# One ring of three PSUM banks for the transposed weights, the transposed outputs and the projection's groups of an attention phase

**Profiler page.** How to read it: one execution, slowest core, us unless ns; L and a number is a source line. 1 busy time by engine, 2 the same in 40 slices (tenths; PEclk the granted TensorE clock), 3 DMA queues, 4 the chain that set the end, 5 groups by cost and what they waited for, 6 DMA issues and landing times. The chain is left out here.

```text
span 4019.0 us, 65469 instructions; the slowest of 8 cores (3974.7 to 4019.0 us)
## 1 busy us (share of the span) xinstructions
PE 3498.3 (87%) x21560; PEld 1736.3 (43%) x21560; DVE 1719.2 (43%) x2861; ACT 1383.1 (34%) x2607; POOL 659.4 (16%) x890
## 2 busy tenths in 40 slices
PE   1687988888599999999997899656769999999999
PEld 0343554544244444444444444224534444444444
DVE  0364666655333333342322444355634443434332
ACT  0264766666212111211111688524621221222121
POOL 1332222200000000000000777314100000000000
PEclk9888999998799999999998999755779999999999
DMA  8265535518746453654455444563553544355432
GB/s 190 69 135 89 88 73 88 100 47 273 226 134 168 132 157 105 166 154 140 113 142 162 167 132 132 156 223 108 163 187 91 157 133 135 97 139 157 122 103 80
DMA packets 530287, 545.79 MB, mean 136 GB/s; under 512 B 20731, under 2 KB 471675, under 8 KB 520652
## 3 DMA queue, kind: packets, MB, share of 16 engines
q1 hardware_dynamic: 524924, 490.71, 40.4%
q0 software_dynamic: 5040, 50.89, 8.4%
HBM read 514.72 MB, written 120.75 MB: 158 GB/s over the span
## 5 line engine op out<-in xcount | busy, mean ns | idle before, releaser
L82 PE MATMUL pb<-t 128*128 128x512 bf16 (+2 forms) x10288 | 2166.1, 368 | 153.9 <-issue 28.6
L82 PEld LDWEIGHTS pb<-t 128*128 128x128 bf16 x10288 | 975.6, 99 | 1260.0 <-issue 275.5
L1149 ACT ACTIVATE t<-pb 128x512 f32<-128x512 f32 (+1 forms) x374 | 218.4, 584 | 1395.6 <-PE pb L82 1395.6
L1111 PE MATMUL pb<-t 128*128 128x512 bf16 x2904 | 629.6, 379 | 0.0
L1213 DVE TENSOR_TENSOR t<-t,pb 128x512 bf16<-128x512 f32 (+1 forms) x374 | 250.8, 670 | 834.1 <-PE pb L82 834.1
L1111 PEld LDWEIGHTS pb<-t 128*128 128x128 bf16 x2904 | 284.1, 98 | 342.4
L1169 DVE TENSOR_TENSOR t<-pb,t 128x512 f32<-128x512 f32 x264 | 182.4, 691 | 544.0 <-PE pb L1111 426.3
L802 DVE CUSTOM_DVE_ANT_0 t<-pb,t 128x832 f32<-128x832 f32 (+2 forms) x272 | 266.2, 979 | 213.5 <-PE pb L582 178.7
L678 ACT ACTIVATE t<-t 128x832 bf16<-128x832 f32 (+2 forms) x272 | 260.0, 956 | 37.0 <-DVE t L802 33.7
L596 PE MATMUL pb<-ident_b,t 128*128 128x128 bf16 (+1 forms) x1792 | 178.4, 228 | 41.1 <-ACT t L686 33.3
L686 ACT COPY t<-pb 128x896 bf16<-128x896 bf16 (+2 forms) x136 | 116.9, 859 | 269.8 <-PE pb L596 249.2
(11 more groups left out here) (151 smaller groups left out, 3025.6 us busy)
## 6 DMA issues: line engine op xcount, KB each, us to landing
t<-WG SPq DMA_DIRECT2D x374, 512.0 KB, 6.0
t<-ada_w SPq DMA_DIRECT2D x48, 1024.0 KB, 12.0
t<-XS SPq DMA_DIRECT2D x66, 512.0 KB, 6.3
t<-x SPq DMA_DIRECT2D x64, 512.0 KB, 7.4
XS<-t SPq DMA_DIRECT2D x34, 512.0 KB, 2.7
t<-nab SPq DMA_DIRECT2D x40, 416.0 KB, 12.2
out<-t SPq DMA_DIRECT2D x32, 512.0 KB, 2.7
WG<-ffn_wg POOLq DMA_DIRECT2D x16, 704.0 KB, 12.2
```

The source lines that it names most:

```text
L82: r = pe.matmul(out, lhsT=ls[i], rhs=rs[i], start=(i == 0), stop=(i == n - 1))
L1111: r = e.matmul(o, lhsT=aT[:, jj, b * 128:(b + 1) * 128], rhs=down(jj, 1)[:, 0, hf * 512:hf * 512 + 512], start=(jj == 0), stop=(jj == NJ - 1))
L1149: e.activation(out=sgs[g % 2][:, :n], in_=bank(K, 2 * (g % 2))[:, :n], func=AF.Silu).then_inc(*s_sg.up())
```

**Starting point.**

| | before |
|---|---|
| time, median of 3 runs | 4008.89 us (4002.96 to 4516.92) |
| profiled execution | 4020.69 us; span of its slowest core 4019.0 us |
| TensorE busy over the span | 3498.3 us, 87% |
| VectorE, ScalarE busy | 1719.2 us (43%), 1383.1 us (34%) |
| attention's main part, 420 to 820 us | TensorE busy 355 of 400 us, granted clock 0.97 to 0.98 |
| its last 48 units, 905 to 1030 us | TensorE busy 102 of 125 us, granted clock 0.81 |

**Task.**

```python
p = h @ w_in
a_out = chunk_token_mlp(p[..., :O_NA_Q], sgu_norm_w, sgu_w, sgu_b)
...
s_nb = jnp.einsum('bqhd,bwkhd->bhqwk', qr, kb).astype(jnp.float32) * scale + bias[None].astype(jnp.float32)
...
s_cx = jnp.einsum('bqhd,bchd->bhqc', qr, k_ctx).astype(jnp.float32) * scale
p = jax.nn.softmax(jnp.concatenate([s_nb, s_cx], axis=-1), axis=-1).astype(v.dtype)
...
return jnp.einsum('bhqwk,bwkhd->bqhd', p_nb, vb) + jnp.einsum('bhqc,bchd->bqhd', p_cx, v_ctx)
```

**Modification.** The private bank 5 of the transposed weights is dropped. Transposed weights, transposed outputs and the other groups draw banks from one ring, 5, 6, 7 (5 and 6 from step 224 on), in the order in which TensorE fills them; each taker waits until the last occupant of its bank has been evacuated. Lists built ahead (`where`, `place`, `ptplace`, `nth`) give each group its bank and its count on `s_mm`. The transposes now always work on 128 weights each, so the weights' buffers grow from 832 to 896 columns, and the last 64 are zeroed once.

```diff
-        pvb, ptb = bank(K, 4), bank(K, 5).bitcast(BF16)
+        pvb = bank(K, 4)
...
+        def seated():
+            where.append(5 + len(freed) % (3 if s < END else 2))
 
         def takes(kind, *_):
+            seated()
+            place[kind, tally[kind]] = len(freed)
             tally[kind] += 1
             freed.append((by[kind], tally[kind]))
+        s = 0
         front(takes)
         for s in range(NU + 5):
             if s == END:
                 R0 = len(freed)
             turned(s, lambda n: takes("o"))
             beside(s, takes)
...
+            if 0 <= s - 2 < NU:
+                seated()
+                ptplace[s - 2] = len(freed)
+                freed.append(last_evp(s - 2))
...
         def rot(r):
-
-            return bank(K, 6 + r % 2 if r < R0 else 6)
+            return bank(K, where[r])
...
                 r = state[0]
                 state[0] += 1
-                for d in (r - 2, r - 1):
-                    if d >= 0 and rot(d) is not None and (6 + d % 2 if d < R0 else 6) == (6 + r % 2 if r < R0 else 6):
-                        sem, n = freed[d]
-                        e.wait_ge(*sem.at(n))
+                before = [d for d in range(max(0, r - 3), r) if where[d] == where[r]]
+                if before:
+                    sem, n = freed[before[-1]]
+                    e.wait_ge(*sem.at(n))
+                elif r < 3:
+                    e.wait_ge(*s_z.at(3))
                 return rot(r)
...
             def turnp(u):
                 nk = na_span(u // 8)[1] + 256
                 e.wait_ge(*s_ex.at(u + 1))
-                if u:
-                    sem, c = last_evp(u - 1)
-                    e.wait_ge(*sem.at(c))
-                else:
-                    e.wait_ge(*s_z.at(1))
+                if u == 0:
+                    e.wait_ge(*s_z.at(6))
+                o = group().bitcast(BF16)
                 for c in range(0, nk, 128):
-                    m = min(128, nk - c)
-                    r = e.transpose(out=ptb[0:m, c:c + 128], in_=Ps[u % 3][:, c:c + m], identity=K.ident_bf[:, :])
+                    r = e.transpose(out=o[:, c:c + 128], in_=Ps[u % 3][:, c:c + 128], identity=K.ident_bf[:, :])
                 r.then_inc(*s_tp.up())
```

More of the change, by code:

```diff
@@ L239, in phaseM0 @@
         gts, aos = p.bufs(2, [128, 512], F32), p.bufs(3, [128, 4, 128], BF16)
-        tms, nmx, Ps, pTs = p.bufs(3, [128, 832], F32), p.buf([128, 64], F32), p.bufs(3, [128, 832], BF16), p.bufs(3, [128, 896], BF16)
+        tms, nmx, Ps, pTs = p.bufs(3, [128, 832], F32), p.buf([128, 64], F32), p.bufs(3, [128, 896], BF16), p.bufs(3, [128, 896], BF16)
         sums, rcs, otok, bos = p.buf([128, 34, 8], F32), p.buf([128, 34, 8], F32), p.bufs(2, [128, 512], BF16), p.bufs(2, [128, 4, 128], BF16)
@@ L293, in ahead, with last_evp @@
                 f(blk0(w + 3) + (i - 17) // 3)
+        def last_evp(u):
+            return (s_pd, u // 2 + 1) if u % 2 else (s_pa, u // 2 + 1)
         by = {"h": s_h, "q": s_q, "k": s_k, "v": s_v, "u": s_u, "g": s_g, "a": s_ga, "o": s_ot}
-        freed, tally = [], dict.fromkeys(by, 0)
+        freed, tally, place, ptplace, where = [], dict.fromkeys(by, 0), {}, {}, []
+        def seated():
+            where.append(5 + len(freed) % (3 if s < END else 2))
         def takes(kind, *_):
+            seated()
+            place[kind, tally[kind]] = len(freed)
             tally[kind] += 1
             freed.append((by[kind], tally[kind]))
+        s = 0
         front(takes)
@@ L307, in phaseM0 @@
             beside(s, takes)
[L308 to L312, removed]
+            if 0 <= s - 2 < NU:
+                seated()
+                ptplace[s - 2] = len(freed)
+                freed.append(last_evp(s - 2))
+        nth = {}
+        for r in range(len(freed)):
+            nth[r] = sum(1 for c in range(r + 1) if freed[c][0] not in (s_pa, s_pd))
         def rot(r):
-            return bank(K, 6 + r % 2 if r < R0 else 6)
+            return bank(K, where[r])
         def nth_of(kind, ti, i):
             return 4 * ti + i if kind in "qku" else blk0(ti) + i
-        def last_evp(u):
-            return (s_pd, u // 2 + 1) if u % 2 else (s_pa, u // 2 + 1)
         def sync(e):
@@ L441, in shift @@
                 if n >= 4:
-                    e.wait_ge(*s_mm.at(place["h", n - 4] + 1))
+                    e.wait_ge(*s_mm.at(nth[place["h", n - 4]]))
                 e.tensor_tensor(out=hbs[n % 4][:, :], in0=tA[:, :], in1=Bb[:, :], op=ALU.add).then_inc(*s_hb.up())
@@ L546, in mod @@
                     else:
-                        for sem, n in freed[R0 - 2:R0]:
-                            e.wait_ge(*sem.at(n))
+                        sem, n = freed[max(r for r in range(R0) if where[r] == 7)]
+                        e.wait_ge(*sem.at(n))
                 e.wait_ge(*s_aw[q % 3].landed(q // 3 + 1))
@@ L646, in evac @@
                     dst = qr[:, i, c:c + 512] if ti else qx[:, i, :]
-                    e.wait_ge(*s_mm.at(r + 1))
+                    e.wait_ge(*s_mm.at(nth[r]))
                     e.mul(out=dst, in_=src[:, tk], mul=0.125).then_inc(*s_q.up())
@@ L685, in evp @@
                     e.wait_ge(*s_pv.at(u - 2))
-                e.copy(out=pTs[u % 3][:, :nc_], in_=ptb[:, :nc_]).then_inc(*s_pa.up())
+                e.copy(out=pTs[u % 3][:, :nc_], in_=rot(ptplace[u]).bitcast(BF16)[:, :nc_]).then_inc(*s_pa.up())
             def evo(n):
                 r = place["o", n]
-                e.wait_ge(*s_mm.at(r + 1))
+                e.wait_ge(*s_mm.at(nth[r]))
                 if n >= 2:
@@ L740, in evac @@
                     if i == 0 and ti:
-                        e.wait_ge(*s_mm.at(place["g", blk0(ti) - 1] + 1))
-                    e.wait_ge(*s_mm.at(r + 1))
+                        e.wait_ge(*s_mm.at(nth[place["g", blk0(ti) - 1]]))
+                    e.wait_ge(*s_mm.at(nth[r]))
                     e.tensor_copy(out=hT[:, :, i * 128:(i + 1) * 128], in_=src.bitcast(BF16).rearrange("p (k t) -> p k t", t=128)).then_inc(*s_h.up())
@@ L790, in gnorm @@
                 if n >= 4:
-                    e.wait_ge(*s_mm.at(place["a", n - 4] + 1))
+                    e.wait_ge(*s_mm.at(nth[place["a", n - 4]]))
                 e.scalar_tensor_tensor(out=vns[n % 4][:, :], in0=gz[:, i, :], scalar=grs[:, n:n + 1],
@@ L809, in evp @@
                     e.wait_ge(*s_pv.at(u - 2))
-                e.tensor_copy(out=pTs[u % 3][:, :nc_], in_=ptb[:, :nc_]).then_inc(*s_pd.up())
+                e.tensor_copy(out=pTs[u % 3][:, :nc_], in_=rot(ptplace[u]).bitcast(BF16)[:, :nc_]).then_inc(*s_pd.up())
             def shares(n):
@@ L819, in share @@
                 if n >= 2:
-                    e.wait_ge(*s_mm.at(place["o", n - 2] + 1))
+                    e.wait_ge(*s_mm.at(nth[place["o", n - 2]]))
                 e.tensor_tensor(out=otok[n % 2][:, :].rearrange("p (h d) -> p h d", d=64), in0=pvb.rearrange("p (h d) -> p h d", d=64),
                                 in1=rcs[:, n, :].unsqueeze(2).broadcast_to([128, 8, 64]), op=ALU.mult).then_inc(*s_on.up())
-            e.memset(bank(K, 5), 0.0).then_inc(*s_z.up())
+            for i in range(5, 8):
+                e.memset(bank(K, i), 0.0).then_inc(*s_z.up())
+            for P in Ps:
+                e.memset(P[:, 832:896], 0.0).then_inc(*s_z.up())
             for n in range(6):
```

**Estimate beforehand.** The prediction took in-order TensorE in layer 0's attention as the bound: 106 us of new waits less 33 us of relief is +73, taken as +56, on 4009 us, giving 4065 us, 8 in 10 between 4018 and 4112.

**Effect.** Run time went up by 2.9%.

The changed kernel took 4122.6 and 4128.9 us against 4003.0 and 4008.9 us of the kernel before: ratio 1.0288, 95% interval 1.027 to 1.0307, some 115 us slower (1.0288 x 4009 = 4124 us, the figure used for the changed kernel below). (In some executions of any kernel the cores of one die run at a lower clock; such cores are left out of all figures here.)

What follows compares the result with a forecast made beforehand.

Steps and rivals of the forecast that it cites:

- its first one: Layer 0's attention, first 1,030 us: TensorE executes in order, so time is added or removed where it idles there.
- Where the new waits are: Attention transposes wait for the previous group's evacuation: 1.6 us behind short groups, 0.3 beside projection groups, 1.5 where ACT evacuates.
- The sum of the new waits, 106 us: Attention transposes: 8.0, 4.4 and 2.7 us of new waits per window of 32 steps, 15 us; 106 us in seven windows.
- The relief, 33 us: Attention transposes no longer wait for the copy of the unit just before: at most 33.3 us in 57 waits removed.
- Some of it should come back; I take +56: In the attention, waits standing behind the new ones shrink, so the net +73 us is taken as +56 us.
- +73 before its discount: Net in the attention: 106 us of new waits less 33 us of relief.
- That slower was forecast: Whole kernel: 4065 us; slower by over 2% given 0.30, within 2% 0.67, faster by over 2% 0.03.

Runs made afterwards that it cites:

- the ten short steps: Changed kernel, but in ten steps of a window, behind a short group or none, transposes reuse the last transposes' bank; 4032.8 us in one execution on all cores.

**Why the prediction was wrong.**

The main cause of the loss is the new wait: with three banks in TensorE's order, the transposed weights of a step take the bank of the group of the step before, and that group is emptied by DVE or ACT only behind their other work of the step. It costs twice, as idle time of TensorE and as a lower clock for its instructions. With a private bank for the transposed weights the kernel took 3985 us; with this wait added to that kernel alone it took 4112 to 4145 us, 1.0283 of before; the changed kernel took 4124 us.

The prediction was 4065 us, +56; measured were +115 us. The step that failed is its first one, that time is added only where TensorE idles. It left TensorE's instructions at their old durations and so put the clock at nothing; with the clock kept up, 42 us came back.

Point by point:

- **Where the new waits are: right.** The prediction put them at the transposes, for the evacuation of the previous group: 1.6 us beside an h group (a short group, the transposes of a block of tokens), 0.3 us beside a long projection group, 1.5 us where ACT evacuates the group. The traces after show 1.0 to 1.5, 0.2 to 0.4 and up to 1.7 us.
- **The sum of the new waits, 106 us: near, partly by luck.** The slowest core after has 124.8 us. Of these 11.4 us are one stall behind a DMA that the kernel before had in another place. The kinds of wait that the sum counted come to 90 us. It had no term for the transposes' waits for an `o` group (a block's output, transposed), 23.3 us: seven in steps without a group of their own, where that group stands third behind, and six in the last 48 units, where the ring has two banks. Nor had it one for the groups' waits for each other, 12.2 us.
- **The relief, 33 us: the wait is gone, its worth does not show.** The transposes no longer wait for the previous copy, and about 6 us of that wait stand at the value product instead. But the kernel with a private bank and the added wait, which has no such relief, is no slower than the ring; the relief and the uncounted waits nearly cancel.
- **"Some of it should come back; I take +56": without a row behind it.** The counted waits were indeed 16 us below their sum, but the waits that were not counted, some 35 us, more than ate that up. A stall of TensorE also does not let DVE get ahead for the next step: DVE's pass over the scores began 0.2 us after the last score product at 532.79, and again in the next two steps, so its evacuation starts anew each time.
- **Put at nothing: the clock. This is the step that failed.** Against the kernel with the private bank and the same padding, TensorE's busy time in the attention of core 1 is 88 us longer for the same number of instructions, and its idle time 43 us longer. The stretch was at 0.92 of the full clock before and at 0.84 after, by estimate 131 and 296 us at 1.2 GHz. With short idle products issued ahead of the wait, and the waits in place, the clock was 0.94 and the kernel 42 us faster (4084 us). In the rows after, the clock fell behind idle times of 1 to 1.5 us that recur in every short step. The Trainium skill ("TensorE: Matmul & The Clock Gate", A second HAM failure mode: psum-queue depth-cycling) tells of such a kernel: it cycles through PSUM banks, TensorE idles briefly and often between groups of products, and the clock swings between its two levels. The trace agrees, with 0.98 and 0.50 in stretches next to each other.
- **Left out: the padding.** The change also makes the seventh transpose of each unit full. The prediction gave it no term. With it alone the kernel took 3986 to 3990 us, 0.9952 of before, a gain of about 20 us.

With the terms as measured: the ring costs 139 us, of which 42 us come back when TensorE is kept busy and 97 us do not; the padding gives about 20 us back; 139 - 20 = 119 us, against 115 us measured. The 97 us stand against the forecast's +73 before its discount. That slower was forecast held; the size did not.

What stays open: the clock's full share, since the added products cost time themselves, so that 42 us is likely less than all of it; how the 97 us divide between the waits and what the relief saves; and the share of the ten short steps, 91 to 110 us, from a single execution on all cores.

**What to carry to other kernels.**

A ring of buffers handed out in the producer's order is only as good as the order in which the consumers empty them: for each taker, find what the buffer held last and where its release stands in the consumer's queue; a pooled third bank can be worse than two banks and a private one. Price a new wait on TensorE twice, as idle time and as lower clock for the instructions behind it, and do not discount a sum of waits unless a row shows the slack. When a change carries a small side edit (here a few padded columns), give it a term of its own: it hid a gain of about 20 us that can be kept without the ring.

**What the runs showed of the hardware.**

- A narrow transpose is dearer than a full one here: with a private bank in both kernels, seven transposes with the last 64 columns wide, up to the first value product, took 0.60 us; with all seven full, 0.40 us. Over the attention that was 55 us of TensorE's busy time on core 1.
- Behind waits of 1.4 to 1.5 us in consecutive short steps the granted clock fell from 0.98 to 0.50 (1.2 GHz), and seven transposes took 0.91 instead of 0.55 us. With 0.57 us of small products ahead of such waits, which left 1.0 to 1.3 us idle, the transposes kept 0.55 us, and the attention's clock was 0.94 instead of 0.84.
